# A hybrid-trunk layer on eight cores: masks packed at chunk 52 instead of 36, and side work ahead of the weight splits behind the own-token blocks

## The chip, the cores and the metric

One Trainium2 chip, all 8 of its cores, one launch. The metric is the device time in microseconds of the slowest core, as the median of several executions. Every core runs the same program on its own inputs.

## The reference, cut to what matters

One layer, 256 tokens, width 2048, all in float32. There are three mixers side by side (a gated short convolution, sliding-window attention, and a gated DeltaNet with two sets of four heads), then an output projection and an MLP:

```python
h    = rms_norm(x, norm1_g)
proj = h @ w_in                        # columns of all three mixers
yc   = conv mixer of cb, cc, cx        # rms-normed per group
ya   = window attention of aq, ak, av  # rms-normed per head
yg   = gated delta rule of gq, gk, gv, gates gb, ga, and silu(gz)
x    = x + concat(yc, ya, yg) @ w_out
x    = x + relu(rms_norm(x) @ w_up)**2 @ w_down
```

Within the delta rule each chunk needs the inverse of a unit lower triangular matrix T = I + A. The kernel builds that inverse by doubling blocks.

## The kernel before

**Work of a core.** Four groups of 64 own tokens by two halves of the output columns make the 8 cores. A core still computes keys, values and gates for all 256 tokens. The weights are streamed once as 328 chunks of 512 KB (`[128, 2, 512]` floats) in one fixed order: 13 blocks of 8 chunks of `w_in` (chunks 0 to 103), 32 chunks of `w_out` (104 to 135), and 192 chunks of the MLP (136 to 327). `CPB` is 8. The 13 blocks are, in order, gk, kv, gv, gq, aq, gk, gz, gz, gv, gq, cc, cx, cb; block 4 (aq) is chunks 32 to 39, block 5 (gk) is 40 to 47, block 7 (gz) is 56 to 63, block 8 (gv) is 64 to 71.

**Two kinds of block.** Blocks of kind gk, kv, gv (the list `WHOLE`) are computed for all tokens, in three products of rounded parts: ScalarE rounds the chunk to its high part (`hi_of`, L635), VectorE subtracts it to get the low part (`lo_of`, L910), and TensorE multiplies 12 times per chunk (L1273 to L1275, 2 slices x 2 token tiles x 3). The other blocks, called own-token blocks here, are multiplied as they landed (L1280, with a halo at L1286) and need no split.

**The order on each engine.** There is no scheduler. Each engine has one instruction stream, written by hand as a loop over the chunk number `c`. TensorE multiplies chunk `c` and then does the side work whose slot is `c`. ScalarE and VectorE run `side_work(c)` and the splits listed by `splits_at(c)`. Engines meet only at semaphores, and an engine that waits holds up all that is behind it. Splits are made early: `SPLIT_AT` puts a chunk three slots ahead, and the first three chunks of a WHOLE block that follows an own-token block are put into the block before it. So chunks 40, 41, 42 are split in slots 34, 36, 38, and chunks 64, 65, 66 in slots 58, 60, 62. Before the change the splits of slots 32 and later come ahead of `side_work(c)`.

**Side work around the change.**
- Slot 32: ScalarE copies block 3 (gq) out of PSUM (L673), TensorE turns it in slot 33. In slots 34, 35, 36 VectorE adds the three other taps of its convolution (L1076), four instructions each; after the third it raises `pair_free`, and TensorE may then start block 5, which uses the same PSUM banks. ScalarE makes the first tap in slot 34 (L759) and SiLU of k, v, q (L767) in slots 34, 35 and 37; SiLU of q waits for all three VectorE taps.
- Slot `C_PACK` = 36: VectorE packs the masks of the small blocks of the inverse, ahead of the convolution tap of the same slot: 4 multiplications (L1051) and 6 reductions (L1055). They are first used at step 9 of the delta rule, in slot 71.
- Slots 46 to 62: attention, one pair of heads per 7 slots. For the second, scores are reduced on VectorE in slot 54 (L1018 to L1028), exponentials on ScalarE in slot 55 (L729, L731).
- Slots 48 to 52: ScalarE copies block 5 (L673), TensorE turns it, VectorE adds its taps in slots 50, 51, 52 (L1076 on `gdn_k`), and the last one raises the `pair_free` that block 7 (chunk 56) waits for.
- Slot 56: ScalarE copies block 6 (gz) to `tok` (L673); TensorE turns it right after chunk 56 (L1298). Slots 62 and 63: delta rule steps on ScalarE (L639, L641, with L715 between). Slot 64: ScalarE copies block 7 to `tok`, TensorE turns it after chunk 64 (L1296).

**Loads.** SyncE issues all weight loads, two chunks each after the first ones, at most 5 in flight. It waits at L495 until TensorE is done with the chunk that used the slot before, and at L504/L510 for earlier loads.

Of the kernel before, what the change touches and what calls it, by code (L numbers as in the profile page):

```python
# [69 lines left out]
def blocks_of(D, HA, DA, KV, HG, DG):  # L70

    conv_w, gdn_w = D // 4, HG * DG
    at_q = 3 * conv_w
    at_k = at_q + HA * DA
    gd_q = at_k + 2 * KV * DA
    gd_k, gd_v, gd_z = gd_q + gdn_w, gd_q + 2 * gdn_w, gd_q + 3 * gdn_w
    return [("gk", gd_k),
            ("kv", at_k),
            ("gv", gd_v), ("gq", gd_q),
            ("aq", at_q),  # L80
            ("gk", gd_k + NB), ("gz", gd_z), ("gz", gd_z + NB), ("gv", gd_v + NB), ("gq", gd_q + NB),
            ("cc", conv_w), ("cx", 2 * conv_w), ("cb", 0)]


def build(nc, x_t, x_own_t, mask, cols, w_kv, weights, out, HA, DA, HG, DG):
# [3 lines left out]
    CPB = KT // KPC  # L89
# [14 lines left out]
    BLOCKS = blocks_of(D, HA, DA, KV, HG, DG)  # L104
    NBLK = len(BLOCKS)
# [3 lines left out]
    WHOLE = ("kv", "gk", "gv")  # L109
# [28 lines left out]
    SMALL = [l for l in range(1, LEVELS) if 2 ** l <= DVE_BLOCK]  # L138

    PACKED = [l for l in SMALL if 2 ** (l + 1) <= DVE_BLOCK]  # L140
    C_PACK = 4 * CPB + 4
    DIAG = 4 + len(PACKED)

    EARLY = 4 * CPB
# [32 lines left out]
    def gdn_at(i, s):  # L177
        return GDN_START[i] + (s * GDN_SPAN[i] // GDN_STEPS if s > 0 else s)
# [5 lines left out]
    def gdn_steps(i, c):  # L184

        return [s for s in range(1, GDN_STEPS) if gdn_at(i, s - 1) == c]

    def splits_at(c):

        return [o for o in SPLIT if SPLIT_AT[o] == c]  # L190
# [4 lines left out]
    with ExitStack() as ctx:  # L195
# [334 lines left out]
        def _(pool):  # L530
# [75 lines left out]
            for c in range(C_MLP):  # L606
                if c == CPB + 2:

                    pool.wait_ge(h_lo_ready, CPB)
                    near = slice(S - OWN - HALO, S)  # L610
                    pool.tensor_tensor(h_own[:], h_hi[:, :, near].bitcast(F32), h_lo[:, :, near].bitcast(F32),
                                       ALU.add).then_inc(h_own_ready, 1)
                for i in range(2):
                    if c == DECAY_AT[i] + 1:
                        decay(i)
                    if c == SILU_AT[0] + 1 and i == 0:
                        pool.wait_ge(att_sum, 1)
                        pool.wait_ge(silu_done, 1)
                        pool.tensor_tensor(buf[4], flat(gdn_k[0][:]), flat(gdn_k[0][:]), ALU.mult).then_inc(gdn_sq, 1)
                    for s in gdn_steps(i, c):  # L620
                        gdn(i, s)

        @block.scalar
        def _(act):
            def hi_of(c):

                act.wait_ge(raw_loaded[LOAD_OF[c] % FLYING], raw_value(c))
                if hi_free(c) > 0:

                    act.wait_ge(chunk_done, hi_free(c))  # L630
                if of_kv(c):
                    w_h, w_l = narrow(c)
                    act.activation(w_h, raw(c), ACT.Copy).then_inc(hi_ready, 1)
                else:
                    act.activation(high(c), raw(c), ACT.Copy).then_inc(hi_ready, 1)  # L635
# [7 lines left out]
            def square(j):  # L643
                act.wait_ge(xt_loaded[j], 16)
                act.activation(buf[4 + j], buf[j][:], ACT.Square).then_inc(x_squared, 1)

            def piece(c):
                act.wait_ge(xt_loaded[KPC * c // CT], 16)
                for k in range(KPC * c, KPC * (c + 1)):
                    last = act.activation(h_hi[:, k], x_turned(k), ACT.Copy, scale=cols_b[:, N1 + k:N1 + k + 1])  # L650
                last.then_inc(h_hi_ready, 1)
# [24 lines left out]
            def side_work(c):  # L676
# [84 lines left out]
                for i in range(2):  # L761
                    if c == SILU_AT[i] - 1:
                        act.preload_act_table_set(SILU)
                    for n, t in enumerate((gdn_k[i], gdn_v, gdn_q[i])):
                        if c == SILU_AT[i] + n + (n == 2):
                            act.wait_ge(conv_step, 9 * i + 3 * (n + 1))
                            act.activation(flat(t[:]), flat(t[:]), ACT.Silu).then_inc(silu_done, 1)  # L767
                    if c == SILU_AT[i] + 3:
                        act.wait_ge(silu_done, 3 * i + 3)
                        act.activation(q_sq[i][:], flat(gdn_q[i][:]), ACT.Square).then_inc(gdn_qsq, 1)  # L770
                    if c == SILU_AT[i] + 4:
                        act.preload_act_table_set(LN_EXP)
                    for s in gdn_steps(i, c):
                        gdn(i, s)
# [105 lines left out]
            for c in range(CHUNKS):  # L880
                if c < CPB - AHEAD:
                    piece(c + AHEAD)
                if c < CPB or c >= EARLY:
                    for o in splits_at(c):
                        hi_of(o)
                if CPB // 2 <= c < CPB // 2 + NCB:
                    square(c - CPB // 2)
                if c == CPB + ROOT_LATE:
                    act.wait_ge(ssum_ready, 1)
                    act.activation(rstd[:], side[:, 3, 0:MT], ACT.Ln, scale=1.0 / D, bias=eps_col[:, 0:1]).then_inc(rstd_ln, 1)  # L890
                    act.wait_ge(rstd_ln, 1)
                    act.activation(rstd[:], rstd[:], ACT.Exp, scale=-0.5).then_inc(rstd_ready, 1)
                side_work(c)
                if CPB <= c < EARLY:
                    for o in splits_at(c):
                        hi_of(o)
            for n in range(NHB):
# [4 lines left out]
        def _(dve):  # L902
            def lo_of(c):

                dve.wait_ge(hi_ready, SPLIT.index(c) + 1)
                if of_kv(c):
                    w_h, w_l = narrow(c)
                    dve.tensor_tensor(w_l, raw(c), w_h.bitcast(F32), ALU.subtract).then_inc(lo_ready, 1)
                else:
                    dve.tensor_tensor(low(c), raw(c), high(c).bitcast(F32), ALU.subtract).then_inc(lo_ready, 1)  # L910

            def piece(c):
                dve.wait_ge(h_hi_ready, c + 1)
                for k in range(KPC * c, KPC * (c + 1)):
                    last = dve.scalar_tensor_tensor(h_lo[:, k], x_turned(k), cols_b[:, N1 + k:N1 + k + 1],
                                                    h_hi[:, k].bitcast(F32), ALU.mult, ALU.subtract)
                last.then_inc(h_lo_ready, 1)
# [14 lines left out]
            def side_work(c):  # L932
# [110 lines left out]
                for i in (1, 0):  # L1043
                    for s in gdn_steps(i, c):
                        gdn(i, s)

                if c == C_PACK:

# [198 lines left out]
            for c in range(CHUNKS):  # L1247
                if c < CPB - AHEAD:
                    piece(c + AHEAD)
                if c < CPB or c >= EARLY:  # L1250
                    for o in splits_at(c):
                        lo_of(o)
                side_work(c)
                if CPB <= c < EARLY:
                    for o in splits_at(c):
                        lo_of(o)
            for n in range(NHB):
# [471 lines left out]
```

## Time and profile before

| | us |
|---|---|
| median of 3 runs | 572.64 |
| lowest, highest | 572.34, 575.51 |
| the profiled execution | 575.07 |
| span of its slowest core (7) | 573.3 |
| spans of the other cores | 565.9 to 571.9 |
| TensorE busy | 489.0 (85%) |
| VectorE busy | 175.2 (31%) |
| ScalarE busy | 142.5 (25%) |
| moved by DMA | 175.71 MB, mean 306 GB/s |

All rows are of core 7, the slowest. In a timeline a number in brackets is the idle time of the engine before the instruction, and what ended it. Times are in microseconds from the start of the span. Several instructions alike are shown as one line with xcount.

### The profile page before, as it was taken

To read this page: it belongs to the slowest core of one execution; us is meant where nothing else is said; L and a number is where in the kernel's file an instruction comes from. 1 tells how busy PE (TensorE), PEld (TensorE's weight loads), DVE (VectorE), ACT (ScalarE), POOL (GpSimd) and SP (SyncE) were. 2 spreads that over 40 slices of the span, in tenths; PEclk is the share of its full clock that TensorE was granted. 3 is DMA by queue.
4 is the path that set the end of the run, shared out by engine and by line. 5 is a ranking of instruction groups with operands and counts; after the bars stand their busy time and mean duration, and the time that the engine had idled before them with its cause. 6 is when DMAs were issued, how large, how long until landed. Compare 5 with 4: busy or idle time off the path is not lost.

```text
span 573.3 us, 7519 instructions; the slowest of 8 cores (565.9 to 573.3 us)
## 1 busy us (share of the span) xinstructions
PE 489.0 (85%) x3092; PEld 240.8 (42%) x3092; DVE 175.2 (31%) x332; ACT 142.5 (25%) x252; POOL 66.1 (12%) x93
## 2 busy tenths in 40 slices
PE   2999997998999999779999999999957666656757
PEld 2899833863586443245553333333212221122212
DVE  3877835516656750574411200000000000000000
ACT  4837326525832151501012101000000000000001
POOL 1098701000303100322000000000000000000000
PEclk9999999999999999887888888888899999999999
DMA  8999879979837998999979999999999999999995
GB/s 251 309 317 336 277 202 250 342 241 296 292 143 270 317 339 260 345 344 340 293 247 306 344 345 342 348 340 312 342 341 348 344 341 318 340 345 347 345 340 163
DMA packets 28178, 175.71 MB, mean 306 GB/s; under 512 B 3024, under 2 KB 5616, under 8 KB 8560
## 3 DMA queue, kind: packets, MB, share of 16 engines
q1 hardware_dynamic: 27424, 173.44, 90.9%
q10 hardware_dynamic: 720, 1.79, 1.3%
q8 instruction: 24, 0.39, 0.3%
q14 instruction: 10, 0.08, 0.0%
HBM read 174.94 MB, written 0.28 MB: 306 GB/s over the span
## 4 chain that ended last, share of the span: by engine, by line
DMA 50%; PE 36%; DVE 8%; ACT 4%; issue 1%; SPq 0%; ACTq 0%; DVEq 0%
DMA landing<-in_weights 26%; PE main L1280 10%; DMA hi_landing<-in_weights 8%; DMA late_landing<-in_weights 8%; DMA spare_landing<-in_weights 5%; PE main L1273 5%; PE main L1275 5%; PE main L1274 4%; PE side L1298 4%; DMA buf<-gate_rows 3%; DVE gdn_k L1076 2%; DVE ring L910 1%; PE main L1286 1%; PE main L1298 1%; DVE gdn_v L1076 1%
## 5 line engine op out<-in xcount | busy, mean ns | idle before, releaser
L952 DVE TENSOR_TENSOR mix<-q_sq 128x256 f32<-128x256 f32 x16 | 6.8, 425 | 236.0 <-ACT q_sq L830 236.0
L1280 PE MATMUL main<-landing,mix 128*64 128x512 f32 x248 | 69.2, 667 | 10.6 <-DMA landing<-in_weights 9.3
L1280 PE MATMUL side<-landing,h_own 128*64 128x512 f32 x216 | 56.1, 660 | 14.5 <-DMA landing<-in_weights 14.5
L1273 PE MATMUL main<-w_hi,h_hi 128*128 128x512 f32 x128 | 53.1, 415 | 14.9 <-DVE ring L910 10.7
L837 ACT ACTIVATE tok<-side,rstd 128x512 f32<-128x512 f32 x16 | 11.0, 688 | 182.1 <-PE side L1280 182.1
L1275 PE MATMUL main<-w_hi,h_lo 128*128 128x512 f32 x128 | 51.4, 401 | 0.0
L1274 PE MATMUL main<-ring,h_hi 128*128 128x512 f32 x128 | 51.3, 401 | 0.0
L1280 PE MATMUL main<-landing,h_own 128*64 128x512 f32 x200 | 49.7, 601 | 0.0
L910 DVE TENSOR_TENSOR ring<-landing,w_hi 128x1024 fp32r<-128x1024 f32 x32 | 40.1, 1256 | 25.1 <-ACT w_hi L635 24.9
L1280 PE MATMUL side<-late_landing,h_own 128*64 128x512 f32 x120 | 30.4, 642 | 8.8 <-DMA late_landing<-in_weights 8.8
L1280 PEld LDWEIGHTS side<-landing,h_own 128*64 128x64 f32 x216 | 15.7, 148 | 52.1 <-issue 40.4
L1273 PEld LDWEIGHTS main<-w_hi,h_hi 128*128 128x128 f32 x128 | 25.1, 196 | 21.9 <-issue 11.8
L635 ACT ACTIVATE w_hi<-landing 128x1024 fp32r<-128x1024 f32 x32 | 33.2, 1053 | 4.2 <-DMA landing<-in_weights 4.1
L1280 PEld LDWEIGHTS main<-landing,mix 128*64 128x64 f32 x248 | 16.7, 148 | 37.2 <-issue 28.5
L1280 PE MATMUL side<-spare_landing,h_own 128*64 128x512 f32 x96 | 24.9, 652 | 6.5 <-DMA spare_landing<-in_weights 6.5
L1274 PEld LDWEIGHTS main<-ring,h_hi 128*128 128x128 f32 x128 | 25.2, 197 | 4.9
L1275 PEld LDWEIGHTS main<-w_hi,h_lo 128*128 128x128 f32 x128 | 24.9, 194 | 5.6
L1280 PE MATMUL side<-hi_landing,h_own 128*64 128x512 f32 x80 | 20.4, 641 | 7.7 <-DMA hi_landing<-in_weights 7.7
L1280 PE MATMUL main<-late_landing,mix 128*64 128x512 f32 x72 | 19.1, 666 | 4.7 <-DMA late_landing<-in_weights 4.7
L590 POOL TENSOR_TENSOR buf<-buf,joins 128x512 f32<-128x512 f32 x12 | 15.7, 1314 | 59.7 <-DVE buf L1180 34.4
L1298 PEld LDWEIGHTS main<-fold,tok 128*64 128x64 f32 x352 | 16.5, 151 | 13.1 <-issue 9.8
L1280 PEld LDWEIGHTS side<-late_landing,h_own 128*64 128x64 f32 x120 | 8.1, 144 | 30.7 <-DMA late_landing<-in_weights 16.7
(284 smaller groups left out, 593.0 us busy)
## 6 DMA issues: line engine op xcount, KB each, us to landing
landing<-in_weights SPq DMA_DIRECT2D x92, 1024.0 KB, 15.0
late_landing<-in_weights SPq DMA_DIRECT2D x28, 1024.0 KB, 15.2
hi_landing<-in_weights SPq DMA_DIRECT2D x21, 1024.0 KB, 15.3
spare_landing<-in_weights SPq DMA_DIRECT2D x12, 1024.0 KB, 15.2
landing<-in_weights SPq DMA_DIRECT2D x14, 512.0 KB, 11.1
landing<-in_w_kv SPq DMA_DIRECT2D x8, 272.0 KB, 5.3
buf<-in_x_t SPq DMA_DIRECT2D x4, 512.0 KB, 10.9
buf<-gate_rows SPq DMA_DIRECT2D x2, 512.0 KB, 11.7
```

The costliest lines, as they stand in the source:

```text
L590: pool.tensor_tensor(tiles(part(l), CT), tiles(comb, CT), over(join(l), CT), ALU.mult).then_inc(gdn_Al, 1)
L635: act.activation(high(c), raw(c), ACT.Copy).then_inc(hi_ready, 1)
L837: act.activation(tok[:, f % 2], side[:, 2 + f % 2], ACT.Copy, scale=rstd2[:, 0:1]).then_inc(hid_copied, 1)
L910: dve.tensor_tensor(low(c), raw(c), high(c).bitcast(F32), ALU.subtract).then_inc(lo_ready, 1)
L952: dve.tensor_tensor(hid[:, f % 2], relu, relu, ALU.mult).then_inc(hid_ready, 1)
L1076: last = dve.scalar_tensor_tensor(to, src, cols_a[:, w:w + 1], to, ALU.mult, ALU.add)
L1273: pe.matmul(o, hi, w_h, start=k == 0, stop=False)
L1274: pe.matmul(o, hi, w_l, start=False, stop=False)
L1275: return pe.matmul(o, lo, w_h, start=False, stop=k == KT - 1)
L1280: return pe.matmul(tiles(bank, CT)[rows], left, raw(c)[:, j * CT:(j + 1) * CT], start=first, stop=last)
L1286: return pe.matmul(tiles(main[:, PAIR[b], 0], CT)[rows], h_own[:, k, 0:HALO], raw(c)[:, j * CT:(j + 1) * CT], start=k < CT, stop=k >= KT - CT)
L1298: ins = pe.matmul(o[rows], left[:, rows], right, start=start, stop=stop)
```

## The change

`C_PACK` moves from slot 36 to slot 52. A new function `ahead_of_side(c)` decides whether splits come ahead of the side work of a slot: in slots 0 to 7, and from slot 32 on only while the block of the slot is a WHOLE one. So in the slots of the own-token blocks the side work now comes first. Splits lie in six such slots only: 34, 36, 38 (chunks 40, 41, 42) and 58, 60, 62 (chunks 64, 65, 66). All other slots keep their order.

```diff
-    C_PACK = 4 * CPB + 4
+    C_PACK = 6 * CPB + 4
...
+    def ahead_of_side(c):
+
+        return c < CPB or (c >= EARLY and BLOCKS[c // CPB][0] in WHOLE if c < NBLK * CPB else False)
...
-                if c < CPB or c >= EARLY:
+                if ahead_of_side(c):
                     for o in splits_at(c):
                         hi_of(o)
...
                 side_work(c)
-                if CPB <= c < EARLY:
+                if not ahead_of_side(c):
                     for o in splits_at(c):
                         hi_of(o)
...
-                if c < CPB or c >= EARLY:
+                if ahead_of_side(c):
                     for o in splits_at(c):
                         lo_of(o)
                 side_work(c)
-                if CPB <= c < EARLY:
+                if not ahead_of_side(c):
                     for o in splits_at(c):
                         lo_of(o)
```

## Rows read from the trace of the kernel before

**Rows 1.** The page: GB/s that DMA moved, in 40 slices of 14.3 us.
```profile
GB/s 251 309 317 336 277 202 250 342 241 296 292 143 270 317 339 260 345 344 340 293 247 306 344 345 342 348 340 312 342 341 348 344 341 318 340 345 347 345 340 163
```

**Rows 2.** Waits of the load queue, 94 to 300, then 300 to 573: total, times, longest.
```profile
SPq L495 <- PE main L1280: 80.6, 23, 7.6
...
SPq L510 <- DMA landing<-in_weights: 102.2, 38, 4.6
```

**Rows 3.** Timeline of TensorE, chunks 40 and 41.
```profile
98.38 0.79 PE L1273 MATMUL main<-w_hi,h_hi 128*128 128x512 f32 x1 [4.28 <-DVEq L1080]
...
101.51 0.40 PE L1274 MATMUL main<-ring,h_hi 128*128 128x512 f32 x1
...
105.15 0.39 PE L1275 MATMUL main<-w_hi,h_lo 128*128 128x512 f32 x1
```

**Rows 4.** Timeline of VectorE, slots 34 to 36.
```profile
91.05 1.75 DVE L1076 SCALAR_TENSOR_TENSOR gdn_q<-main,cols_sb,gdn_q 128x64 f32<-128x64 f32 x8
93.56 1.22 DVE L910 TENSOR_TENSOR ring<-landing,w_hi 128x1024 fp32r<-128x1024 f32 x1 [0.76 <-ACT w_hi L635]
94.70 0.89 DVE L1051 TENSOR_TENSOR x_sb<-x_sb,in_block 128x128 f32<-128x128 f32 x4
...
97.41 0.86 DVE L1076 SCALAR_TENSOR_TENSOR gdn_q<-main,cols_sb,gdn_q 128x64 f32<-128x64 f32 x4
```

**Rows 5.** Timeline of ScalarE, slots 34 to 37.
```profile
88.82 1.06 ACT L635 ACTIVATE w_hi<-landing 128x1024 fp32r<-128x1024 f32 x1
89.78 0.91 ACT L759 ACTIVATE gdn_q<-main,cols_sb 128x64 f32<-128x64 f32 x4
...
92.46 1.07 ACT L635 ACTIVATE w_hi<-landing 128x1024 fp32r<-128x1024 f32 x1
98.30 0.42 ACT L767 ACTIVATE gdn_q<-gdn_q 128x256 f32<-128x256 f32 x1 [4.77 <-DVE gdn_q L1076]
```

**Rows 6.** Timeline of VectorE, slots 50 to 55.
```profile
129.04 5.02 DVE L1076 SCALAR_TENSOR_TENSOR gdn_k<-main,cols_sb,gdn_k 128x255 f32<-128x255 f32 x12 [1.04 <-ACT gdn_k L759]
134.21 0.42 DVE L1018 CUSTOM_DVE_ANT_0 fm_a<-side,band 128x256 f32<-128x256 f32 x1 [0.15 <-DVE gdn_k L1076]
```

**Rows 7.** Timeline of ScalarE, slots 55 and 56.
```profile
135.62 0.51 ACT L729 ACTIVATE fm_a<-fm_a,nmx 128x256 f32<-128x256 f32 x1 [3.95 <-DVE esi L1028]
...
136.71 0.67 ACT L673 ACTIVATE tok<-main,rstd_own 128x512 f32<-128x512 f32 x1
```

**Rows 8.** Timeline of TensorE, chunks 54 to 56 and the turn of block 6.
```profile
133.16 2.79 PE L1280 MATMUL main<-landing,h_own 128*64 128x512 f32 x12
137.43 0.69 PE L1298 MATMUL main<-fold,tok 128*64 128x64 f32 x16 [1.47 <-ACT tok L673]
```

**Rows 9.** Timeline of TensorE, side work of slot 59.
```profile
141.98 0.66 PE L1456 MATMUL side<-half,vals 128*64 128x128 f32 x8 [0.55 <-ACT half L734]
```

**Rows 10.** Timeline of ScalarE, slots 62 to 64.
```profile
143.39 1.04 ACT L635 ACTIVATE w_hi<-landing 128x1024 fp32r<-128x1024 f32 x1
...
149.52 0.61 ACT L715 ACTIVATE half<-buf 128x512 f32<-128x512 f32 x1
...
150.94 1.04 ACT L635 ACTIVATE w_hi<-landing 128x1024 fp32r<-128x1024 f32 x1
151.89 0.67 ACT L673 ACTIVATE tok<-main,rstd_own 128x512 f32<-128x512 f32 x1
```

**Rows 11.** Timeline of TensorE, the turn of block 7.
```profile
152.61 1.10 PE L1296 MATMUL main<-fold,tok 128*128 128x64 f32 x8 [1.01 <-ACT tok L673]
```

**Rows 12.** Timeline of TensorE, slot 96: its longest stop after block 5.
```profile
238.17 0.38 PE L1298 MATMUL main<-halo_fold,tok 128*64 128x3 f32 x4 [3.37 <-ACT tok L673]
```

**Rows 13.** Busy time by stretch: length, PE, PEld, DVE, ACT, POOL, PEclk (granted), DMA share, GB/s.
```profile
137.50:141.00 3.50, 3.50 (x32) 1.50 (x32) 1.37 (x2) 3.47 (x4) 0.00 (x0) 1.00 1.02 335
...
238.10:244.80 6.70, 6.63 (x46) 3.79 (x47) 1.11 (x2) 1.08 (x5) 0.00 (x0) 0.50 1.00 335
```

**Rows 14.** Timeline of ScalarE, slot 90, its wait for the rows of the gates.
```profile
229.45 0.63 ACT L715 ACTIVATE half<-buf 128x512 f32<-128x512 f32 x1 [7.69 <-DMA buf<-gate_rows]
```

## The prediction

> **What bounds the kernel now.** I read the speed of the loads first, then who holds them up, then the places where TensorE stops. In the slices of the page the DMA moves 340 GB/s and more for nearly all of the last third, but between 57 and 300 us it often drops, down to 143 [rows 1]. The load queue tells why. Before 300 us it waits at L495 for TensorE to be done with a slot (80.6 us on L1280 alone); after 300 it waits at L510 for its own earlier loads, 102.2 us in the largest row [rows 2]. So there are two stages: TensorE sets the pace up to about 300 us, then the memory does, with a queue that starts from wherever TensorE has let it get to. A microsecond that TensorE gains before 300 us starts the saturated stretch a microsecond earlier, and should come out at the end in full. A microsecond gained on VectorE or ScalarE counts only where TensorE stands still for it. Three such places touch the change.
>
> Place A, start of chunk 40. TensorE stands still for 4.28 us, until 98.38 [rows 3], for `pair_free` of block 3. VectorE raises it after the last tap of slot 36, which runs 97.41 to 98.27, right behind the masks [rows 4].
> Place B, turn of block 6. TensorE is done with chunk 56 at about 135.96 and stands still 1.47 us [rows 8] for ScalarE's copy at 136.71. That copy comes right after the exponentials of slot 55, which waited 3.95 us for VectorE [rows 7]. VectorE in turn went straight from the 12 taps of block 5 to the scores at 134.21, with 0.15 us between [rows 6].
> Place C, turn of block 7. TensorE stands still 1.01 us [rows 11] for ScalarE's copy at 151.89, which follows a split without a gap [rows 10].
>
> **Place A: what is gained.** The masks lie from 94.70 to 97.41, so they cost 2.71 us of VectorE there [rows 4], and leave. The new order gives the rest. On ScalarE the split of chunk 40 stands at 88.82, ahead of the first tap at 89.78 [rows 5]; now the tap comes first. It starts about where the split started, and with its 0.91 us is done at about 89.9. VectorE then does the slot-34 tap, which took 0.87 (half of the x8 row of 1.75) [rows 4], until 90.9. ScalarE does SiLU of k to 90.9 and the high part of chunk 40 to 91.8; VectorE's low part of 40 follows until 93.0 (1.2 us, as in [rows 4]), and the taps of slots 35 and 36 until about 94.7 (0.87 and 0.86). The low part of chunk 41 now comes after the last tap; it is done at 95.9, and is not needed until chunk 41, 2.7 us after the start of 40. So TensorE starts at about 94.8 in place of 98.38: 3.6 us gained. The 0.7 us that it still stands is less than stops of 1.01 and 1.47 [rows 8, 11].
> Then there is the clock. From 98.38 to 101.51 TensorE starts 7 products, 0.447 us apart, and from 101.51 to 105.15 it starts 16, 0.2275 us apart [rows 3]: after the stop it works at the lower level of 1.2 GHz, then at 2.4 GHz. Without the long stop the 7 take 1.59 instead of 3.13, another 1.5 us. Place A: 3.6 + 1.5 = 5.1 us. ScalarE stays ahead: SiLU of q, which waited 4.77 us until 98.30 [rows 5], now runs at 94.8, and the splits and the copy behind it move up by 3.5 us; chunk 42's low part is ready at about 99.1, two chunks (5.4 us) after 94.8 it is wanted at 100.2. Bounds: 2.7 (masks only) to 5.1.
>
> **Place B: what the masks cost at slot 52.** They are coded ahead of the third tap of block 5. That tap is the last third of the 5.02 us row at 129.04 [rows 6]. VectorE had no idle time there and 0.15 us behind, so the 2.71 us go in whole, and everything from 134.21 on moves: scores, exponentials, the copy at 136.71, the turn at 137.43. TensorE waited for exactly this chain [rows 7, 8]. Price 2.7 us. `pair_free` of block 5 comes late too: it rose at 129.04 + 5.02 = 134.1 [rows 6] and chunk 56, the last of three in the row that ends at 135.95 [rows 8], started at about 135.1; now it rises at 136.8. So TensorE first stands 1.7 us ahead of chunk 56, works 0.86, and stands 2.4 us behind it, which lies within the same 2.7 and is no further price. Bounds: 0, were the masks hidden after all, to 2.7 plus what the clock takes (below).
>
> **The splits behind side work in slots 58, 60, 62.** In 58 the high part of chunk 64 changes places with a table load and in 60 that of 65 with two small copies; ScalarE was busy through both and the sum is the same, and chunk 64 is wanted only after the five own-token chunks that still follow. I cost these at nothing. Their cover is the busy TensorE; without it each high part would cost its 1.05 us. Place C is another matter. The high part of 66 stood at 143.39 [rows 10], in time that ScalarE had free before it waited for TensorE's sums. Now it comes behind all of slot 62, where the roots end at 149.5, and ahead of L715 at 149.52. From there to the copy at 151.89 ScalarE has no gap, so the copy moves by the spacing of 0.95 (150.94 to 151.89) [rows 10], and the turn with it: price 0.95 us. On VectorE the low part of 66 now ends at about 151.8 and holds up the scaling of k and what follows by some 2 us; TensorE wants these products about 4 us later than they were ready, so they are covered. Were they not, up to 2 us more.
>
> **Sum.** 5.1 − 2.7 − 0.95 = 1.45 us gained, 0.25%. On the profiled execution it gives 575.07 − 1.45 = 573.6 (span 573.3, 1.8 us around it). That execution lies 2.4 above the median, within the spread of the runs, so I take 1.45 off the median: 571.2. The measurement tells about 0.5% (2.9 us) from no change, so the likeliest case reads as no change.
>
> **The clock at place B.** The copy of slot 96 kept TensorE idle for 3.37 us [rows 12], and the next 6.7 us were granted 0.50, which is 1.2 GHz; after the 1.47 us of place B it stayed at 1.00 [rows 8, 13]. The new stops of 1.7 and 2.4 us lie between. I take it that the clock stays, since TensorE works between the two and neither is as long as 3.37. If it falls, a stretch like that of place A costs 1.5 us less the 0.55 us that TensorE spent waiting at 141.98 [rows 9]: 1.0 us, and 572.2. A stretch like that of slot 96 costs half of 6.7 less 0.55, 2.8 us, and the sum turns to 1.35 us slower.
> The Trainium skill, "TensorE: Matmul & The Clock Gate", What's actually happening, says "the default state is throttled, and activity releases the throttle". By this rule, which speaks against the change, the two new stops would send the array back to the low level. The trace agrees on place A and on slot 96 and cannot show it for a stop that is broken in two.
>
> **Rivals.**
> - The masks are hidden at slot 52 and cost nothing: 5.1 − 0.95 = 4.15 gained, 568.5 us. For it: VectorE is 31% busy. Against it: [rows 6, 7].
> - The clock falls at B. Short stretch: 572.2. Long stretch, the one that ends on the other side: 572.64 + 1.35 = 574.0. It decides from 1.45 us of loss on, that is, from a low stretch of about 4 us (half of 4, less 0.55).
> - The gain does not reach the end: ScalarE waits 7.69 us for the rows of the gates until 229.45 [rows 14]. If these land at a time of the memory's own choosing, everything before is lost: 572.6. Against it: their issue in slot 86 hangs on TensorE's steps, and the loads ahead of them on TensorE's slots, so both should move together.
>
> **How the numbers follow.** Forecast, 1.45 gained: 0.52. Masks hidden, 568.5: 0.12. Clock falls for a short stretch, 572.2: 0.14. For a long one, 574.0: 0.10. Gain lost on the way, 572.6: 0.12. Range 568.5 to 574.2. Its lower end is the hidden-mask case and its upper end the long stretch; I add nothing but 0.2 us. Faster by over 0.5% (under 569.8): the hidden masks and the lower tail of the forecast's runs, 0.17. Slower by over 0.5% (over 575.5): the long stretch together with the uncovered 2 us of place C, 0.08. Within: 0.75.
>
> **What would show it.** After: the stop ahead of chunk 40 under 1 us and no low clock near 98; L1051 and L1055 between the second and the third tap of `gdn_k`; a stop of about 1.7 us ahead of chunk 56 and of 2.4 us ahead of the turn of block 6; a stop of 2.0 us ahead of the turn of block 7. The lead of TensorE over before should read about 5.1 us at chunk 41, 2.4 at the turn of block 6, 1.45 after that of block 7 and at 300 us. I am wrong if that lead changes in the delta rule (150 to 300 us), where I expect nothing, or if the saturated stretch takes another length.

## The result, and the profile after

The changed kernel is slower: ratio 1.0033 with a 95% interval of 1.0020 to 1.0047, which is 1.9 us (medians of all 20 runs of each: 575.20 us against 573.76). Forecast were 1.45 us in the other direction. Every ratio leaves out the runs in which cores of one half of the chip ran clearly longer at a lower clock; of the 17 runs of the changed kernel that stay, six still have cores 6 and 7 at a mean clock of 0.93, and the other eleven have a median of 574.4 us, against 572.9 for the 12 of the kernel before.

The profiled execution has a slowest core (3) of 571.8 us. Its timeline of TensorE where block 4 ends and chunk 40 starts answers to [rows 3]:

```profile
87.55 5.32 PE L1284 MATMUL main<-landing,h_own 128*64 128x512 f32 x24
94.53 0.50 PE L1277 MATMUL main<-w_hi,h_hi 128*128 128x512 f32 x1 [1.65 <-DVEq L1084]
...
98.51 0.39 PE L1279 MATMUL main<-w_hi,h_lo 128*128 128x512 f32 x1
```

The stop is 1.65 us where it was 4.28, and the products behind it start every 0.23 us from the first on, so the low clock is gone too. But it is not the 0.7 us of the forecast. VectorE and GpSimd there (answers to [rows 4]):

```profile
88.73 0.86 DVE L1080 SCALAR_TENSOR_TENSOR gdn_q<-main,cols_sb,gdn_q 128x64 f32<-128x64 f32 x4 [5.95 <-ACT gdn_q L763]
90.62 2.14 DVE L914 TENSOR_TENSOR ring<-landing,w_hi 128x1024 fp32r<-128x1024 f32 x1 [1.03 <-ACT w_hi L639]
92.68 1.74 DVE L1080 SCALAR_TENSOR_TENSOR gdn_q<-main,cols_sb,gdn_q 128x64 f32<-128x64 f32 x8
```
```profile
89.78 1.89 POOL L623 TENSOR_TENSOR x_sb<-gdn_k 128x1024 f32<-128x1024 f32 x1 [21.56 <-ACT gdn_k L771]
```

The low part of chunk 40 took 2.14 us, not 1.22: it was issued while GpSimd squared k, which in the kernel before came behind it (at 91.78 us). It ends 1.09 us after GpSimd does (92.76 against 91.67).

Place B, VectorE and then TensorE (answer to [rows 6, 8]):

```profile
123.76 3.34 DVE L1080 SCALAR_TENSOR_TENSOR gdn_k<-main,cols_sb,gdn_k 128x255 f32<-128x255 f32 x8 [1.04 <-ACT gdn_k L763]
127.02 0.89 DVE L1055 TENSOR_TENSOR x_sb<-x_sb,in_block 128x128 f32<-128x128 f32 x4
...
129.78 1.64 DVE L1080 SCALAR_TENSOR_TENSOR gdn_k<-main,cols_sb,gdn_k 128x253 f32<-128x253 f32 x4
131.58 0.42 DVE L1022 CUSTOM_DVE_ANT_0 fm_a<-side,band 128x256 f32<-128x256 f32 x1 [0.15 <-DVE gdn_k L1080]
```
```profile
127.88 1.94 PE L1284 MATMUL main<-landing,h_own 128*64 128x512 f32 x8
131.53 1.08 PE L1284 MATMUL main<-landing,h_own 128*64 128x512 f32 x4 [1.71 <-DVEq L1084]
134.79 1.12 PE L1302 MATMUL main<-fold,tok 128*64 128x64 f32 x16 [2.19 <-ACT tok L677]
135.70 3.63 PE L1284 MATMUL main<-landing,h_own 128*64 128x512 f32 x8
```

The masks lie from 127.02 to 129.78, no gap before and 0.15 us behind, and TensorE stands 1.71 and 2.19 us. The last row is the news: 8 products take 3.63 us, where the same 8 took 1.89 to 1.94 in the kernel before. The clock fell.

Place C, ScalarE and TensorE (answer to [rows 10, 11]):

```profile
148.56 1.04 ACT L639 ACTIVATE w_hi<-landing 128x1024 fp32r<-128x1024 f32 x1
149.50 0.62 ACT L719 ACTIVATE half<-buf 128x512 f32<-128x512 f32 x1
...
151.88 0.67 ACT L677 ACTIVATE tok<-main,rstd_own 128x512 f32<-128x512 f32 x1
```
```profile
152.60 1.16 PE L1300 MATMUL main<-fold,tok 128*128 128x64 f32 x8 [1.96 <-ACT tok L677]
...
154.52 0.63 PE L1279 MATMUL main<-w_hi,h_lo 128*128 128x512 f32 x1
154.94 0.63 PE L1277 MATMUL main<-w_hi,h_hi 128*128 128x512 f32 x1
155.37 0.63 PE L1278 MATMUL main<-ring,h_hi 128*128 128x512 f32 x1
```

The high part of 66 stands in front of L719, the stop has grown from 1.01 to 1.96 us, and behind it the products start 0.43 us apart. The busy times of three stretches of the same core, columns as in [rows 13]:

```profile
133.00:139.90 6.90, 5.11 (x27) 2.26 (x28) 2.08 (x4) 5.75 (x10) 0.00 (x0) 0.51 0.78 242
140.00:150.50 10.50, 10.50 (x58) 5.86 (x56) 3.03 (x7) 7.14 (x11) 0.24 (x1) 1.00 0.82 281
...
153.50:156.90 3.40, 3.40 (x10) 2.73 (x10) 3.40 (x2) 3.36 (x4) 2.41 (x1) 0.50 0.02 7
```

TensorE was granted 1.2 GHz for 6.8 us at place B and again for 3.4 us at place C. In the profile the clock fell at B on all 8 cores (for 3.4 us on three, 6.8 on five) and at C on five of them.

**One measure for all kernels.** From here on I compare the time at which TensorE has finished a chunk, counted from when it finished chunk 31, the last before the change acts; each number is the median of the 8 cores of one profile (the mean of the two in the middle). (Core 3 above: chunk 31 done at 84.99, chunk 71 at 178.99, which gives 94.00.)

| kernel | chunk 41 | 56 | 57 | 64 | 71 | 132 |
|---|---|---|---|---|---|---|
| before | 19.5 | 49.9 | 52.9 | 65.6 | 91.4 | 215.4 |
| changed | 15.3 | 47.7 | 52.7 | 65.6 | 94.0 | 217.3 |

Gained at A: 4.2 us. At chunk 57 only 0.3 of it is left, at chunk 64 none, and at chunk 71 it is a loss of 2.6. Chunk 132 is less well known in the kernel before: six cores have it at 214.1 to 216.9, cores 6 and 7 at 222.2 and 223.1.

### The profile page after: what moved, and what is told of

Same layout as the page of the kernel before. It is cut to its first block, busy times and chain, and to the rows that moved or that the text cites. A ratio compares the mean times of both kernels' runs of the same rounds, so it can differ in the third digit from the quotient of the medians.

```text
span 571.8 us, 7519 instructions; the slowest of 8 cores (566.1 to 571.8 us)
## 1 busy us (share of the span) xinstructions
PE 469.8 (82%) x3092; PEld 235.2 (41%) x3092; DVE 174.0 (30%) x332; ACT 142.8 (25%) x252; POOL 66.1 (12%) x93
## 3 DMA queue, kind: packets, MB, share of 16 engines
q1 hardware_dynamic: 27424, 173.44, 90.6%
## 4 chain that ended last, share of the span: by engine, by line
DMA 51%; PE 35%; DVE 9%; ACT 4%; issue 1%; ACTq 0%; SPq 0%; DVEq 0%
DMA landing<-in_weights 24%; DMA late_landing<-in_weights 10%; PE main L1284 9%; DMA hi_landing<-in_weights 8%; DMA spare_landing<-in_weights 6%; PE main L1277 5%; PE main L1279 4%; PE main L1278 4%; PE side L1302 4%; DMA buf<-gate_rows 3%; DVE gdn_k L1080 2%; DVE ring L914 2%; PE main L1290 1%; PE main L1302 1%; DVE gdn_v L1080 1%
## 5 line engine op out<-in xcount | busy, mean ns | idle before, releaser
L1284 PE MATMUL main<-landing,mix 128*64 128x512 f32 x248 | 62.1, 608 | 13.4 <-DMA landing<-in_weights 12.1
L1284 PE MATMUL side<-landing,h_own 128*64 128x512 f32 x216 | 50.7, 599 | 18.5 <-DMA landing<-in_weights 18.5
L1277 PE MATMUL main<-w_hi,h_hi 128*128 128x512 f32 x128 | 52.7, 411 | 12.3 <-DVE ring L914 10.6
L1284 PE MATMUL main<-landing,h_own 128*64 128x512 f32 x200 | 51.8, 620 | 1.7 <-DVEq L1084 1.7
L914 DVE TENSOR_TENSOR ring<-landing,w_hi 128x1024 fp32r<-128x1024 f32 x32 | 41.6, 1306 | 21.3 <-ACT w_hi L639 20.9
L1284 PE MATMUL side<-late_landing,h_own 128*64 128x512 f32 x120 | 28.6, 602 | 12.9 <-DMA late_landing<-in_weights 12.9
L1284 PEld LDWEIGHTS side<-landing,h_own 128*64 128x64 f32 x216 | 14.5, 136 | 52.5 <-issue 33.3
L1284 PE MATMUL side<-hi_landing,h_own 128*64 128x512 f32 x80 | 19.1, 600 | 10.0 <-DMA hi_landing<-in_weights 10.0
## 6 DMA issues: line engine op xcount, KB each, us to landing
late_landing<-in_weights SPq DMA_DIRECT2D x28, 1024.0 KB, 15.3
```

Of the source, the lines that this page charges most:

```text
L1277: pe.matmul(o, hi, w_h, start=k == 0, stop=False)
L1284: return pe.matmul(tiles(bank, CT)[rows], left, raw(c)[:, j * CT:(j + 1) * CT], start=first, stop=last)
```

## The experiments

All are built on the kernel before or the changed one, and timed against the kernel before on the same chip.

**masks52**: the masks alone.

```diff
-    C_PACK = 4 * CPB + 4
+    C_PACK = 6 * CPB + 4
```

> The kernel before with the masks alone moved to slot 52; the order of splits and side work is that of before. Theory 1 (two stops and the clock): at chunk 40 TensorE gains about 4.2 us (2.7 of masks, 1.5 of low clock that is not there), at the turn of block 6 it loses 2.7 us and the clock falls there (1 to 2.8 us more); nothing changes at the turn of block 7, whose stop stays 1.0 us with the clock at 1.00 after it. Sum: between 0.5 us faster and 1.3 us slower than before. Theory 2 (the masks are harmless, the order is what costs): 4 us faster. Theory 3 (the masks at slot 52 are all of the loss): 1.9 us slower, like the changed kernel.

Measured: ratio 0.9983 (0.9968 to 0.9998), 1 us faster. That is 0.5 us beyond the end of theory 1's range, which lies inside the interval; the 4 us faster of theory 2 and the 1.9 us slower of theory 3 lie outside it. Chunk 41 at 15.2, chunk 71 at 91.4: the 4.2 us of A are all given back at B. The clock fell at B on all 8 cores and nowhere at C, whose stop stayed 1.0 us.

**order_only**: the changed kernel with the masks back at slot 36.

```diff
-    C_PACK = 6 * CPB + 4
+    C_PACK = 4 * CPB + 4
```

> The new order with the masks left at slot 36. Theory 1: at chunk 40 the masks come after the low part of chunk 40 and the second tap as before, so the stop stays near 4 us and nothing is gained; at the turn of block 6 nothing changes (stop 1.5 us); at the turn of block 7 the stop grows from 1.0 to 1.95 us. If the clock falls behind that stop as in the changed kernel, 1 + 1.5 = 2.5 us slower in all, else 1 us slower. Theory 2 (the order alone costs all): 1.9 us or more slower, and masks52 then 4 us faster. Theory 3: no change.

Measured: ratio 1.0058 (1.0037 to 1.0079), 3.3 us slower. The stop ahead of chunk 40 stayed 4.25 us; the one at C was 1.94 and the clock fell behind it on 4 of 8 cores. Chunk 71 at 93.5, 2.1 us behind before; 0.4 of it was there at chunk 41, where four cores and not three had the long low stretch. The median hides a spread: the four cores without a fall at C stand at 92.1 to 92.3, the four with one at 94.7 to 96.3, and the time is that of the slowest core. So the new order is a loss by itself, by what it does at C.

**masks44_order4**: masks where VectorE was idle, new order in block 4 only.

```diff
-    C_PACK = 6 * CPB + 4
+    C_PACK = 5 * CPB + 4
...
-        return c < CPB or (c >= EARLY and BLOCKS[c // CPB][0] in WHOLE if c < NBLK * CPB else False)
+        return c < CPB or c >= 5 * CPB
```

> Masks at slot 44, where VectorE stood idle for 8.4 us in the trace of before, and the new order in the slots of block 4 only (34, 36, 38); block 7 keeps the old order. Theory 1: the gain at chunk 40 (4.2 us) stays and both prices go, so TensorE's lead is 4.2 us at every chunk from 41 to 132 and the time is 4 us (0.7%) below before. A rival, that the load stage or the rows of the gates swallow TensorE's lead: the lead stands at chunk 71 but the time is that of before.

Measured: ratio 0.9919 (0.9906 to 0.9931), 4.7 us faster. Chunk 71 at 87.2, 4.2 us ahead. The lead arrives.

**masks44**: the same without any new order; one line against before.

```diff
-    C_PACK = 4 * CPB + 4
+    C_PACK = 5 * CPB + 4
```

> The kernel before with the masks alone moved to slot 44; no change of order anywhere. In masks52 the stop ahead of chunk 40 was 1.6 us in the old order, in the changed kernel 1.7 in the new one. Theory A (the order of the split and the side work buys nothing in slots 34 to 38, since the low part of chunk 40 or that of 41 stands ahead of the last tap either way): TensorE's lead over before is 4.2 us from chunk 41 on, as in masks44_order4, and the ratio is 0.992 again. Theory B (the order is worth 1 us there, as predicted): the lead is 3.2 us.

Measured: ratio 0.9919 (0.9900 to 0.9938). Chunk 41 at 15.2, not 15.3. Theory A holds: in the slots of block 4 the new order buys nothing. VectorE of core 1 in this kernel, 90 to 97 us:

```profile
90.92 1.23 DVE L910 TENSOR_TENSOR ring<-landing,w_hi 128x1024 fp32r<-128x1024 f32 x1 [5.91 <-ACT w_hi L635]
92.06 1.75 DVE L1076 SCALAR_TENSOR_TENSOR gdn_q<-main,cols_sb,gdn_q 128x64 f32<-128x64 f32 x8
94.57 1.23 DVE L910 TENSOR_TENSOR ring<-landing,w_hi 128x1024 fp32r<-128x1024 f32 x1 [0.76 <-ACT w_hi L635]
```

In the old order two low parts of 1.23 us stand ahead of the last tap. In the new one there is a single one, but it waits 1.03 us for its high part and then runs 2.14. The masks at slot 44 lie in idle time: on core 0 the last reduction starts at 110.75 and the next row of VectorE at 116.84.

**masks44_order**: masks44 with the whole new order, which leaves slots 58 to 62 as the difference to masks44_order4 (`C_PACK = 5 * CPB + 4` in the changed kernel).

> Masks at slot 44 and the whole new order, so that against masks44_order4 only slots 58, 60 and 62 differ. If the price of the new order there is the high part of chunk 66 on ScalarE alone: chunk 71 comes 0.95 us later than in masks44_order4, with a stop of 1.95 us ahead of the turn of block 7. If the clock falls behind that stop: 1.5 to 3 us more on the cores where it does, so 0.95 to 4 us later; it fell there on 5 of 8 cores in the changed kernel and on 4 of 8 in order_only. If the scaling of k on VectorE, held up in the changed kernel, were the price, the lead would shrink between chunks 66 and 71.

Measured: ratio 0.9955 (0.9937 to 0.9972), chunk 71 at 89.7. Split by the clock, the cores tell the prices apart. From chunk 64 to chunk 71 there are 26.8 us on the three cores without a fall, 28.4 on cores 0 and 3 with 3.4 us at half clock and 29.9 to 30.0 on cores 1, 6 and 7 with 6.8 us; masks44_order4 has 25.8 on all cores. So the high part of 66 costs 1.0 us, and the clock 1.6 or 3.1 on top. Chunk 64 comes at 61.4 in both kernels, so slots 58 and 60 cost nothing; the price is that of slot 62. From chunk 65 to 71 every core has 20.9 us, so what VectorE held up was covered. Stretches of core 7 and of core 4, which has the same stop and no fall:

```profile
150.80:157.60 6.80, 6.80 (x21) 5.64 (x22) 6.80 (x5) 6.73 (x7) 3.09 (x2) 0.50 0.20 86
```
```profile
148.00:154.00 6.00, 6.00 (x31) 5.10 (x32) 6.00 (x5) 5.93 (x6) 3.12 (x2) 1.00 0.55 172
```

**filled**: the changed kernel with TensorE kept at work in its stops.

```diff
+            def keep_busy(b, n):
+
+                for _ in range(n):
+                    pe.matmul(main[:, PAIR[b], 0], h_hi[:, 0, 0:P], flat(h_hi[:, 0:2]), start=True, stop=True)
...
+                if i == 0 and b == 7:
+                    keep_busy(6, 7)
                 if i == 0 and b > AT_KV + 1:
                     pe.wait_ge(pair_free, b - 2)
...
+                if b in (6, 7):
+                    keep_busy(b, {6: 8, 7: 8}[b])
```

> The changed kernel, with products that nobody reads (128x512, 0.23 us each) put into TensorE's stream where it stands still: 7 ahead of chunk 56, 8 ahead of the turn of block 6, 8 ahead of the turn of block 7. They end before what is waited for, so no stop ends earlier. Theory 1: with TensorE at work the clock stays at 1.00 at both places, and chunk 71 comes 1 to 3 us earlier than in the changed kernel on the cores that had low stretches at both places; the time is about 2 us below the changed kernel. Rival (the waits alone, clock of no account): same time as the changed kernel, or later by what the fillers push.

Measured: ratio 0.9987 (0.9974 to 0.9999) where the changed kernel has 1.0033: 2.6 us, by work that nobody reads. No core had a low clock between 19 and 235 us; chunk 57 at 51.4 in place of 52.7, chunk 71 at 90.8 in place of 94.0. The two stretches of place B and C on core 1, in filled and then in the changed kernel:

```profile
133.00:140.00 7.00, 6.89 (x45) 3.43 (x43) 3.03 (x12) 4.65 (x9) 0.00 (x0) 1.00 1.00 327
151.00:158.00 7.00, 6.87 (x35) 5.52 (x34) 7.00 (x5) 6.89 (x9) 5.54 (x2) 1.00 0.49 172
```
```profile
135.00:141.70 6.70, 5.35 (x28) 2.34 (x28) 2.24 (x4) 5.30 (x10) 0.00 (x0) 0.50 0.72 241
155.40:158.80 3.40, 3.40 (x9) 2.66 (x9) 3.40 (x3) 3.36 (x4) 2.20 (x1) 0.50 0.02 7
```

The waits are what they were, now with work in them (chunk 56 is done at 47.7 in both kernels); only the clock is different. This settles that the clock is a cause and not a sign.

**filled_b7**: the changed kernel with the fillers of slot 64 alone.

> The changed kernel with the 8 unread products ahead of the turn of block 7 alone. The clock may fall at the turn of block 6 as in the changed kernel and must not fall at the turn of block 7: chunk 71 then comes at the time of chunk 65 plus 20.9 us on every core, where the changed kernel has 22.8 to 23.4 us on five cores and 20.9 on the others for chunk 64 plus the turn taken off. Between filled and the changed kernel in time.

Measured: ratio 0.9994 (0.9982 to 1.0006), chunk 71 at 91.6; chunk 65 to 71 took 20.9 us on every core. B fell on all cores (3.4 us on five, 6.8 on three), C on none. It lies between, as expected; 0.8 of its 2.4 us over the changed kernel was there at chunk 64 already, where more of its cores had the short stretch at B. My comparison figures for the changed kernel, 22.8 to 23.4 us, mixed up two stretches: in the changed kernel too, chunk 65 to 71 takes 20.9, and the fall lies in chunk 65 itself.

**masks44_late_fill** and **masks44_fill6**: masks44 with fillers in the two longest stops that are left, slots 96 and 103, first 11 and 12, then 6 and 6 products of the half-array form.

> masks44 with unread products in the two longest stops that are left: 11 half-array products (128x64 by 512, 0.21 us each, 2.4 us) ahead of the turn of block 11 in slot 96, where TensorE stands 2.8 to 4.2 us, and 12 (2.6 us) ahead of the first step of the second inverse in slot 103, where it stands 3.35 us. If the clock is what a long stop costs beyond its own length, no stretch at 0.5 is left near 238 and 255 us and chunk 132 comes 2 to 4 us earlier than in masks44. If the fillers overrun a wait, less. If the stage behind does not care, chunk 132 leads and the time does not.

> masks44_late_fill with 6 unread half-array products at each of its two places. There the 11 took 4.7 us (0.43 each), longer than the stop of 3.2 to 4.1 us of slot 96, so they pushed the turn; 6 take 2.6 us and end inside both stops. If the clock stays at 1.00 with them: TensorE reaches chunk 97 at 151.1 to 151.3 us after chunk 31 or earlier on the cores with short stops and chunk 132 at 209.0 to 210.5, 1.5 to 2.5 us ahead of masks44 (211.70). The time 1 to 2 us below masks44, about 0.989 of before. If what is left of the stops is enough for the clock to fall: like masks44.

Measured: 0.9913 (0.9894 to 0.9932) and 0.9927 (0.9912 to 0.9943). The clock fell on no core up to 300 us in both. The 11 products in slot 96 of the first took 4.7 us and not the 2.4 expected, longer than the stop, and pushed the turn behind them. Chunk 132 came at 210.9 and at 207.8, where masks44 has 211.2 (the 211.70 of the expectation is the upper of its two middle cores). But the 3.4 us that fill6 has on TensorE did not come out as time, where 1 to 2 us were expected: a miss. The load queue shows where they went. Stretches of masks44_fill6, core 2:

```profile
228.00:252.00 24.00, 22.52 (x194) 10.02 (x190) 18.61 (x32) 7.14 (x14) 6.98 (x5) 1.00 1.00 345
252.00:300.00 48.00, 45.22 (x476) 23.18 (x476) 18.49 (x41) 9.81 (x22) 5.08 (x4) 1.00 0.99 334
```

The DMA is at 1.00 and 0.99 there: the memory already sets the pace. The load of chunk 172 landed 234.5 us after chunk 31 in fill6 and in masks44 alike (medians of the cores).

**masks44_copy64**: masks44, and in slot 64 ScalarE copies block 7 before it splits chunk 67.

```diff
-                if c < CPB or c >= EARLY:
+                if c < CPB or (c >= EARLY and c != 8 * CPB):
                     for o in splits_at(c):
                         hi_of(o)
...
-                if CPB <= c < EARLY:
+                if CPB <= c < EARLY or c == 8 * CPB:
                     for o in splits_at(c):
                         hi_of(o)
```

> masks44, and in slot 64 alone ScalarE's copy of block 7 comes ahead of the high part of chunk 67, so the turn of block 7 no longer waits for that split. It is the opposite of what the change did in slot 62. If this stop is ScalarE's in-order time and nothing else, it goes from 1.0 us to about 0.1, chunk 71 comes 0.95 us earlier than in masks44 (86.15 us after chunk 31 in place of 87.10), and the time is 0.9 us below masks44, ratio 0.990. If VectorE or GpSimd holds the next steps instead, the 0.95 us are gone again by chunk 95.

Measured: ratio 0.9893 (0.9874 to 0.9912), median 566.55 against 572.62. The stop is 0.06 us, chunk 71 at 86.15 and chunk 95 at 142.6, still 0.95 ahead of masks44. This is the best kernel of the study beside the next.

**masks44_both**: this and the 6 fillers in one kernel.

> Both of the above in one kernel: chunk 132 at 208.0 to 209.5 us after chunk 31, and 0.988 of before, if both gains are there and add.

Measured: 0.9896 (0.9879 to 0.9914), chunk 132 at 206.8, where masks44_copy64 has 209.3. Again TensorE leads and the time does not follow: medians of 566.43 and 566.55 us on one chip.

**All kernels in one table**, by chunk 71:

| kernel | chunk 71, lead over before | ratio |
|---|---|---|
| changed | −2.6 | 1.0033 |
| order_only | −2.1 | 1.0058 |
| filled_b7 | −0.2 | 0.9994 |
| masks52 | −0.1 | 0.9983 |
| filled | +0.6 | 0.9987 |
| masks44_order | +1.6 | 0.9955 |
| masks44_order4 | +4.2 | 0.9919 |
| masks44 | +4.3 | 0.9919 |
| masks44_late_fill | +4.3 | 0.9913 |
| masks44_fill6 | +4.3 | 0.9927 |
| masks44_copy64 | +5.2 | 0.9893 |
| masks44_both | +5.2 | 0.9896 |

The time follows the lead at chunk 71 within 1.3 us. It is furthest off in order_only, whose cores lie 4 us apart at that chunk.

## Why the prediction was wrong

**The bound, and where a lead counts.** Right for places A, B and C, as the table shows. Wrong in its reach: "up to about 300 us" is too late. Leads made at chunks 96 to 103 (near 230 to 250 us) were lost in masks44_fill6 and masks44_both, with the DMA at 0.99 to 1.00 from 228 us on.

**Place A, 5.1 us.** It was 4.2. The masks' 2.7 and the clock's 1.5 came as forecast. The third term was mis-sized: the new order was to bring 0.9 and brought 0 (chunk 41 at 15.3 in the new order, 15.2 in the old). I gave the low part of chunk 40 1.2 us; it took 2.14 beside GpSimd. The Trainium skill, "SBUF — State Buffer", section SBUF: two separate sides, says that GpSimd and a VectorE operation with two SBUF inputs take a shared port pair as an exclusive lock, one blocking the other for its whole length. The trace agrees: 2.14 against 1.22 us, with the end 1.09 us behind GpSimd's. No experiment took GpSimd out of the way, so this cause is read from the trace and not tested.

**Place B, 2.7 us.** The waits were right to about 0.2 us (1.7 and 2.4 forecast, 1.71 and 2.19 measured). The step that failed is "I take it that the clock stays". It fell on every core, in masks52 as well, and filled shows that this cost 1.3 us by chunk 57 and, at chunk 64, 1.6. The waits alone would put chunk 64 at 61.4 + 2.7 = 64.1 (61.4 is masks44_order4). In masks52 it comes at 64.5 on the cores with 3.4 us of low clock and at 65.6 to 65.9 on those with 6.8. So the fall costs 0.4 or about 1.6 us there; I had worked out 1.0 or 2.8. Part of the difference is that the low stretch began inside the stop: on core 3 it starts at 133.0 and the turn at 134.79, and TensorE was busy for 5.11 of its 6.9 us. Half of 5.11, less the same 0.55, gives an estimate of 2.0 us in place of 2.8; the rest is open.

**Place C, 0.95 us.** The wait was right: 1.0 us in masks44_order on cores whose clock stayed. Another step failed here: I gave the stop no price for the clock at all, and no reason for it. In the changed kernel the fall cost 1.6 us more on five of eight cores (in masks44_order, 1.6 or 3.1 on five): from chunk 64 to 71 before has 25.8 us and the changed kernel 28.3 as the median. Why it falls on some cores and not on others, behind the same stop, is not shown.

**The sum by the table.** 4.2 gained at A, 4.3 lost from chunk 41 to 64 (2.7 of waits, 1.6 of clock), 2.5 lost from 64 to 71 (1.0 and 1.5): −2.6 at chunk 71, and −1.9 us in time. The two clock terms, 3.1 us, turn a gain of 0.5 into the loss. The rival "the clock falls at B" had the mechanism and 0.24 of the chances, and missed that place C would do the same.

**The other rivals.** Masks hidden at slot 52: refuted by the rows of place B. The gain lost on its way by the rows of the gates: refuted for A to C by masks44. The Trainium skill, "TensorE: Matmul & The Clock Gate", What's actually happening, has the array throttled by default and released by activity, and the prediction cited this as a rule against the change. The trace now agrees also for a stop broken in two: behind 1.71 and 2.19 us, with 0.9 us of work between, the clock fell on all 8 cores.

## What to carry to other kernels

When work is moved on an engine, read what stands behind it in its new place: here 2.7 us went from one stop of TensorE into the front of another, while a slot eight earlier had 8 us of idle VectorE and was worth 4.7 us. Price a stop of TensorE twice, once by its length and once by what the clock may take after it; a stop that grows from 1.0 to 1.95 us cost 1.0 us of waiting and up to 3.1 of clock. A lead on the compute side is worth its full length only as long as the loads still wait for it; look at the DMA share of the stretch, and at when the loads land, before counting it.

## What the runs showed of the hardware that was not expected

- After a stop of 1.94 to 1.96 us, with TensorE at work right up to it, the clock fell on 5, 4 and 5 of 8 cores in three kernels (changed, order_only, masks44_order), for 3.4 or 6.8 us. After stops of 1.5 to 1.7 us that stood alone it fell on none. So cores of masks44_order are 3 us apart for this alone. Nor is a longer stop certain to bring it: behind the stop of 3.12 us in slot 96 of masks44_copy64 it did not fall on cores 0 and 3.
- A stop in two pieces, 1.7 and 2.2 us with 0.9 us of work between, made it fall on all 8 cores of all three profiles that have it without fillers (changed, masks52, filled_b7).
- Unread products in a stop kept it at 1.00, also where the stop had been 3.1 to 4.2 us long; in masks44_fill6 a rest of up to 1.4 us of stop was left without a fall.
- A low part that takes 1.23 us on VectorE took 2.14 and 2.91 us, and the scaling of k 3.38 in place of 1.23, while GpSimd ran (changed kernel, 90.6, 154.1 and 150.8 us). All three ended 1.1 us after GpSimd's own row did.
